# Loads for a second mixer moved behind the loads of the expert rows, and its transposes spread over four PSUM banks

### Which function is being tuned?

```python
# layer 1 (the second), after x = x + hierarchical_moe(...) of layer 0
h = rmsnorm(x, g_mix[1])
z = h @ w_in_pool[0]                                     # 1024 x 1024
mix = multiscale_pool(z[..., :768], w_pool_mix[0], pool_scale[0])
xa = memory_cross_attention(z[..., 768:], mem_k, mem_v)
x = x + jnp.concatenate([mix, xa], axis=-1) @ w_o[1]     # 1024 x 1024

def hierarchical_moe(...):                               # per token: 2 of 32 experts
    for e in range(32):
        a = jax.nn.silu(t @ w_gate[e]) * (t @ w_up[e])
        y = y + comb[:, e:e + 1] * (a @ w_down[e])
```

### What was edited?

In SyncE's program the loads of w_mix, scale_b and w_out[1] go from their places ahead of `moe_done` to a place behind the loads of the rows. In the transposes of `norm_turned(3)`, banks 0, 1, 6 and 7 are used in turn, where it was 0 and 1, so that TensorE waits for the low part of four k back, where it was two. The other transposes keep two banks.

```diff
@@ sync @@
                     sp.wait_ge(sem("gu_full"), PAIRS - 2)
                     sp.dma_start(w_pool.rearrange("p k n -> p (k n)"), feat(w_in_pool[0]))\
                         .then_inc(sem("w_pool_in"), 16)
-                    sp.wait_ge(sem("y_full"), PAIRS - 2)
-                    sp.dma_start(w_mix[0:HW].rearrange("p (g c) n -> p g c n", c=2),
-                                 w_pool_mix[0].rearrange("g (c p) n -> p g c n", c=2)).then_inc(sem("w_mix_in"), 16)
-                    sp.dma_start(scale_b, row(pool_scale[0]).to_broadcast([P, MW])).then_inc(sem("w_mix_in"), 16)
-                    sp.wait_ge(sem("gu_full"), PAIRS)
...
-                if l == 0:
-                    sp.dma_start(w_out[1].rearrange("p k n -> p (k n)"), feat(w_o[1])).then_inc(sem("w_out_in"), 16)
                 sp.wait_ge(sem("moe_done"), l + 1)
                 for t in range(NT):
                     for j in range(2):
                         sp.dma_start(YL[t][:, j, :], y_dram[l][j * S + t * P:j * S + (t + 1) * P, :])\
                             .then_inc(sem(f"yl_in_{t}"), 16)
+                if l == 0:
+
+                    sp.wait_ge(sem("gu_full"), PAIRS)
+                    sp.dma_start(w_out[1].rearrange("p k n -> p (k n)"), feat(w_o[1])).then_inc(sem("w_out_in"), 16)
+                    sp.wait_ge(sem("y_full"), PAIRS - 2)
+                    sp.dma_start(w_mix[0:HW].rearrange("p (g c) n -> p g c n", c=2),
+                                 w_pool_mix[0].rearrange("g (c p) n -> p g c n", c=2)).then_inc(sem("w_mix_in"), 16)
+                    sp.dma_start(scale_b, row(pool_scale[0]).to_broadcast([P, MW])).then_inc(sem("w_mix_in"), 16)
@@ helpers @@
+        def turn_bank(m, k):
+
+            return (0, 1, 6, 7)[k % 4] if m == 1 else k % 2
+
@@ scalar, turned @@
-                    act.activation(TOK_HI[:, k, :], bank(k % 2), ACT.Copy, scale=g).then_inc(sem("tok_hi"), 1)
+                    act.activation(TOK_HI[:, k, :], bank(turn_bank(m, k)), ACT.Copy, scale=g).then_inc(sem("tok_hi"), 1)
@@ vector, turned @@
-                        ins = dve.scalar_tensor_tensor(out=TOK_LO[:, k, :], in0=bank(k % 2),
+                        ins = dve.scalar_tensor_tensor(out=TOK_LO[:, k, :], in0=bank(turn_bank(m, k)),
@@ tensor, norm_turned @@
-                    if k >= 2:
-
-                        if n == 3:
-                            pe.wait_ge(sem("tok_lo"), KD + k - 1)
-                        else:
-                            pe.wait_ge(sem("hT_act" if k % 2 == 0 else "hT_dve"), KD // 2 * HALVED[n] + k // 2)
+                    if n == 3:
+                        if k >= 4:
+                            pe.wait_ge(sem("tok_lo"), KD + k - 3)
+                    elif k >= 2:
+                        pe.wait_ge(sem("hT_act" if k % 2 == 0 else "hT_dve"), KD // 2 * HALVED[n] + k // 2)
...
-                        ins = pe.transpose(bank(k % 2)[:, t * P:(t + 1) * P], rows_of(n)[:, t, k:D:KD], ident[:, :])
+                        ins = pe.transpose(bank(turn_bank(int(n == 3), k))[:, t * P:(t + 1) * P], rows_of(n)[:, t, k:D:KD],
+                                           ident[:, :])
```

More of the change, by code:

```diff
@@ L977, in turned @@
                     if gain_of is None:
-                        ins = dve.tensor_tensor(TOK_LO[:, k, :], bank(k % 2), hi, ALU.subtract)
+                        ins = dve.tensor_tensor(TOK_LO[:, k, :], bank(turn_bank(m, k)), hi, ALU.subtract)
                     else:
-                        ins = dve.scalar_tensor_tensor(out=TOK_LO[:, k, :], in0=bank(k % 2),
+                        ins = dve.scalar_tensor_tensor(out=TOK_LO[:, k, :], in0=bank(turn_bank(m, k)),
                                                        scalar=GN[:, gain_of, k:k + 1], in1=hi, op0=ALU.mult,
```

### What does the profiler show before the change?

One profiled execution on the slowest core, in us unless ns is written; L12 is line 12 of the kernel. 1 busy time (PEld: TensorE's weight loads), 2 busy tenths in 40 slices (PEclk: granted clock), 3 DMA queues, 4 the chain that ended last, 5 costly groups with the idle time before them and its releaser, 6 DMA issues. The chain is left out here.

```text
span 1033.6 us, 11726 instructions
## 1 busy us (share of the span) xinstructions
PE 806.6 (78%) x4748; PEld 530.0 (51%) x4748; DVE 308.9 (30%) x627; ACT 243.4 (24%) x534; POOL 104.8 (10%) x149
## 2 busy tenths in 40 slices
PE   5998899897399987777704989899649998777860
PEld 3685455684355544444403878778335554444520
DVE  4156777422411110110137117232331111101006
ACT  5155666212011110110124015221201111101112
POOL 4010111100101110100020000000011111010000
PEclk9999999999599999999955989579859999999995
DMA  9500000427879999999981002400879999999936
GB/s 340 222 1 1 1 1 1 168 98 285 333 287 420 419 421 419 420 419 422 396 312 47 1 1 81 184 21 1 331 289 363 418 420 419 420 420 421 419 147 244
DMA packets 50184, 259.19 MB, mean 251 GB/s; under 512 B 13744, under 2 KB 14800, under 8 KB 24912
## 3 DMA queue, kind: packets, MB, share of 16 engines
q1 hardware_dynamic: 40688, 241.56, 57.5%
q0 software_dynamic: 9440, 16.84, 4.6%
HBM read 251.94 MB, written 23.20 MB: 266 GB/s over the span
## 5 line engine op out<-in xcount | busy, mean ns | idle before, releaser
L1563 PE MATMUL bank<-WE,T 128*64 128x256 f32 x1408 | 163.0, 388 | 28.1 <-DMA WE<-in_w_expert_gate_dram 13.3
L1563 PEld LDWEIGHTS bank<-WE,T 128*64 128x64 f32 x1408 | 106.3, 140 | 91.5 <-issue 33.2
L1121 DVE TENSOR_TENSOR T<-bank,T 128x256 f32<-128x256 f32 x32 | 13.6, 425 | 272.0 <-ACT T L819 272.0
L1576 PE MATMUL bank<-WE,T 128*64 128x512 f32 x352 | 80.4, 598 | 16.6 <-ACT T L826 15.0
L1563 PE MATMUL bank<-WIN,T 128*64 128x256 f32 x640 | 74.1, 387 | 18.1 <-DMA WIN<-in_w_expert_gate_dram 10.6
L528 POOL DMA_INDIRECT expert_rows<-T,SIDX x32 | 32.1, 1004 | 411.3 <-DVE T L1128 411.3
L819 ACT ACTIVATE T<-bank 128x256 f32<-128x256 f32 x32 | 12.3, 384 | 261.0 <-PE bank L1563 261.0
L1563 PEld LDWEIGHTS bank<-WIN,T 128*64 128x64 f32 x640 | 48.5, 139 | 47.2 <-issue 18.0
L1426 PE MATMUL bank<-ident,XN 128*128 128x128 f32 x112 | 25.3, 369 | 57.6 <-DVE XN L924 50.6
L519 POOL DMA_INDIRECT HT<-xn_rows,GIDX x32 | 32.7, 1021 | 320.1 <-DVE GIDX L1108 304.6
L1128 DVE COPY T<-bank 128x512 f32<-128x512 f32 x32 | 22.1, 692 | 134.7 <-PE bank L1576 134.7
(11 more groups left out here) (287 smaller groups left out, 1267.6 us busy)
## 6 DMA issues: line engine op xcount, KB each, us to landing
WE<-in_w_expert_gate_dram SPq DMA_DIRECT2D x44, 1024.0 KB, 23.0
WE<-in_w_expert_up_dram SPq DMA_DIRECT2D x44, 1024.0 KB, 24.2
WE<-in_w_expert_down_dram SPq DMA_DIRECT2D x44, 1024.0 KB, 24.8
WIN<-in_w_expert_gate_dram SPq DMA_DIRECT2D x20, 1024.0 KB, 25.4
WIN<-in_w_expert_up_dram SPq DMA_DIRECT2D x20, 1024.0 KB, 25.3
XN<-in_w_expert_down_dram SPq DMA_DIRECT2D x20, 1024.0 KB, 23.9
WE<-in_w_o_dram SPq DMA_DIRECT2D x2, 4096.0 KB, 30.5
WE<-in_w_in_pool_dram SPq DMA_DIRECT2D x1, 4096.0 KB, 39.0
```

The costliest lines, as they stand in the source:

```text
L1563: ins = pe.matmul(out_[half(e), :], XGT[:, b, k, half(e)], units[e][:, k * FE:(k + 1) * FE], start=(k == 0), stop=(k == KD - 1))
L1576: ins = pe.matmul(bank(6 + j)[half(e), :], AT[:, k, half(e)], units[e][:, k * D + j * 512:k * D + (j + 1) * 512], start=(k == 0), stop=(k ...
```

### How long did it take before?

| what | value |
|---|---|
| median of 3 runs | 1034.63 us (1034.36 to 1036.26) |
| profiled execution: its time, its span | 1035.32 us, 1033.6 us |
| mean granted TensorE clock | 0.911 of full |
| busy share: PE, DVE, ACT, POOL | 78%, 30%, 24%, 10% |
| moved over the span | 259.19 MB, mean 251 GB/s |
| w_pool: from issue to landing (4096 KB) | 39.0 us |
| w_o, both layers (4096 KB each) | 30.5 us median |
| granted clock 505 to 515, 520 to 565.4, 565.4 to 582, 582 to 600 us | 1.00, 0.50, 0.87, 1.00 |
| GB/s 515 to 520, 520 to 525, 525 to 530, 530 to 535 us | 273, 372, 351, 72 |
| last copy of expert results (L1128) begins, takes | 515.69 us, 0.69 us |
| first split of w_o (ScalarE, L681) begins | 619.26 us |
| VectorE adds the rows of the last tile (L1159) from | 550.99 us |

### Faster or slower?

The edit saved 1.6% of the run time.

The changed kernel takes 1018.5 us (median of 4 runs, 1016.73 to 1019.57) where the kernel before takes 1035.22 us beside it: a ratio of 0.9836 with a 95% interval of 0.9817 to 0.9856, 16.7 us less. The profiled execution took 1016.73 us, with a span of 1014.9 us and a mean granted clock of 0.923.

A forecast was written before the change was run, and what follows sets the result against it. A chain of transfers between the first layer's experts and the second mixer sets the time, with TensorE idle; then VectorE's splits bound it. 1034.6 less 9.3 (loads) less 1.5 (banks) gives 1023.8 us, range 1020 to 1028.

The forecast's parts named there:

- That the moved loads held the last scatter: Layer 0 experts to second mixer: with only w_pool ahead, scatter ends about 522, row loads go out about 523, not 533.36.
- That VectorE's splits of w_pool would then set the start: Before the second mixer: rows at 530.5, splits bound at 532.3 or up to 2 us earlier; removes 8.5 to 10.5, taken 9.3.
- That the moved loads would cost nothing later: After the row loads: the moved 5 MB land by about 547 us, long before their first use at 619.
- That four banks are worth 1.5 us: Second mixer's transposes: four banks remove about three gaps, 2.1 us; half-clock projection gives part back, leaving 1.5 us.
- The way to slower: Scatter needs 16 us regardless, row loads share engines with w_o, last rows land at 554; about 1036.5 us, slower 0.02.

### Why was the prediction right on the side and wrong on the size?

The main cause of the gain of 16.7 us (1035.22 to 1018.5) is that the 4 MB load of w_o no longer lies in flight beside the last scatter of expert rows; with w_o alone put back ahead of the rows the changed kernel took 1027.19 instead of 1018.27 us, 8.9 us more. The second cause is that TensorE's transposes run without gaps and bring the full clock forward; with the four banks alone the kernel took 1030.03 us where the kernel before took 1034.86, and with the moved loads alone 1024.74. The mixing weights and the scale have a smaller part: with them put back ahead of the rows the first add came 14.84 us after the scatter instead of 12.81.

**That the moved loads held the last scatter: right.** Forecast: row loads out at about 523 us instead of 533.36. Measured: 522.81. In the trace's list of transfers the last scatter took 15.1 us from issue to landing before and 5.1 us after. The packets of GpSimd's queue, by which the scatter goes, show where the time went. In the kernel before, in the windows 517.1 to 521.1, 521.1 to 528.1 and 528.1 to 532.3 us:

```profile
q0 software_dynamic: 2, 0.00, 0.0%
q0 software_dynamic: 90, 0.19, 7.6%
q0 software_dynamic: 54, 0.00, 0.7%
```

And in the changed kernel, from 516.5 to 519.5 us:

```profile
q0 software_dynamic: 135, 0.18, 16.4%
```

(Number of packets, MB, share of the 16 engines.) With w_o in flight the scatter's own rows, 0.19 MB, began to move 4 to 5 us after its issue and were spread over about 6 us, and small packets without rows followed up to its landing at 532.2; without w_o nearly all of them had moved within 3 us. With w_o alone put back ahead, the mixing weights and the scale behind, the rows again began to move 4 us after the issue (at 521.5 us) and took about 6 us. The Trainium skill's page "DMA: Bandwidth & Descriptors", in "Queues, rings and completion order", says that a transfer's increment of its semaphore lands only after every earlier write of the same DMA engine, across its queues. The traces agree with that: the scatter goes by GpSimd's queue, w_o by SyncE's, and with w_o ahead the row loads went out 15.9 us after the scatter, with it behind 6.2. But a late increment is not all of it: by the packets above the scatter's rows were late as well. How the 10 us divide between the rows and the increments is not measured.

**That VectorE's splits of w_pool would then set the start: right, but mis-sized.** Forecast: the first add at 532.3, up to 2 us earlier, a term of 9.3 us. Measured: at 529.39, with no idle time ahead of it (0.56 us of this is the experts' earlier end). The rows, forecast 7.5 us after their loads go out, were there by then: the first four landed 5.0 us after issue (median), where it was 6.6. The first split came 2.7 us sooner after the scatter (4.48 against 7.22 us), because the 1 MB of mixing weights and scale no longer shared the queue with w_pool. With these put back and only w_o behind, it was 6.50 us. The stretch from scatter to first add shrank by 10.9 us.

**That the moved loads would cost nothing later: right.** Forecast: landed by about 547 us. The last of them, the scale, landed at 549.4 (issued at 527.99, 21.4 us), w_o at 545.7. ScalarE's first split of w_o, at 619.26 before, began at 600.72, earlier with everything else, and from the projection's first copy to the end the kernel took 453.6 us where it was 454.9.

**That four banks are worth 1.5 us: this is the step that failed.** I counted three gaps of 0.7 us, 2.1 us, and took some back because "the projection then starts at the half clock": the step took the clock's rise as given, whatever the gaps do. It is not. The clock was at 1.00 from about 548.9, 1.1 us before the projection began; before, it rose 4.3 us into the projection. The gaps were 2.19 us, as counted. The stretch from the transposes to the projection's first copy shrank by 6.0 us (22.31 to 16.31). The clock explains the other 3.8 us: 1.8 us ahead of the projection (the busy time of the transposes went from 7.24 us down to 5.32), and 2.0 us in the projection up to its first copy (13.22 down to 11.24). Over whole executions the four banks alone gave less than the 6.0 us, 4.8 us between the medians (2.4 to 6.2 us by the interval of the ratio), still clear of 1.5 us. Two runs show that the gaps were what held the clock. With four banks and the loads as before, the clock was at 1.00 some 2.9 us after the transposes began instead of 13.4. With the loads moved, two banks and the gaps filled by transposes that nobody reads, it was there after 4.1 us instead of 11.0 without the filling, and the stretch was 1.65 us shorter in spite of twelve more transposes. The page "TensorE: Matmul & The Clock Gate" of the Trainium skill says in Part 1 that the throttled state is the default and activity releases it; these rows agree.

**The way to slower did not happen.** It had the row loads go out 16 us after the scatter whatever is queued, and then share the engines with w_o until 554 us. They went out after 6.2 us, and w_o behind them did not hold them up: the first four landed 5.0 us after issue, the last four 8.0 (medians; 6.6 and 9.9 before). Its sum was also 0.3 us off: 1034.6 plus the 3.1 us from 551 to 554, less 1.5, is 1036.2 and not 1036.5 us.

The forecast sum was 9.3 plus 1.5, 10.8 us, and 1023.8 us. With the measured sizes, 10.9 plus 6.0, it is 16.9 us, and 1034.6 less 16.9 is 1017.7 us, near the 1018.5 measured. The 4.5 us missing from the banks' term put the time outside the range of 1020 to 1028; the other term alone would not have.

### What carries over to other kernels?

Ask of each large prefetch what completion it shares the DMA engines with: a 4 MB load that nobody needs for 100 us made a small scatter, on which everything waited, land 10 us later, on another queue. When a wait of TensorE between short matmuls is removed while the granted clock is at 0.50, price not only the wait but the matmuls of the whole stretch up to where the clock rose before, here 3.8 us of clock for 2.2 us of gaps.

### What did the runs show of the hardware that was not expected?

With gaps of 0.7 us after every 2 us of transposes the granted clock stayed at 0.50 for the whole 9.4 us of the transposes, in the kernel before and with the moved loads alone; the same transposes without gaps ran at 1.00 from 2.8 to 4.5 us after their start in six traces of five kernels, whether four banks or useless work had closed the gaps. And 1 MB in smaller rows (the mixing weights and the scale), issued behind the 4 MB of w_pool on the same queue, delayed w_pool's arrival by 2.0 us with w_o behind the rows, and by about 3 us with w_o ahead of them (first split 7.22 to 7.49 us after the scatter, 4.32 us without them).
